# Two chunks of a gated delta rule at once, with the attention of the same mixer moved under its convolved products

## The diff under test

The order of the even mixer's products becomes `q`, `k`, `va`, `z1`, `c`, `z0`. The attention's units run beside `z1` and `c` (finer steps are given to both), and scores are taken for two heads at a time. Where the mask was 0 or a large negative number and the exponentials were multiplied by the count of patterns, the mask now holds the logarithm of the count. The squares of q and k are summed one convolved tile at a time, beside the convolution. Once the products are done, chunks 0 and 2 of the delta rule run in one generator and chunks 1 and 3 in a second, which starts ten steps later; each has buffers (`Rule`) and four PSUM banks of its own. The state still passes from chunk to chunk. Squares and the gate are taken inside the rule, chunk by chunk, and the gate now comes before the norm's factor. The attention's half of the mixer's output is turned and split at the start of the rule, and the rule's half beside the first steps of the output product. Some fp32 products with 64 moving columns, here and in the odd mixer, take 128, whose second half the next head overwrites.

```diff
         if l == 0:
             w = a["even_w_in"][0]
-            tiles = by_cols(w, 8, 1536, 1536) + by_rows(w, 8, 3072, 260) + by_rows(w, 8, 3332, 260)
-            tiles += by_cols(w, 8, 0, 1024) + by_rows(w, 8, 1024, 512) + out(a["even_w_out"][0], 8)
+            tiles = by_cols(w, 8, 0, 1024) + by_rows(w, 8, 1024, 512) + by_rows(w, 8, 3332, 260)
+            tiles += by_cols(w, 8, 1536, 1536) + by_rows(w, 8, 3072, 260) + out(a["even_w_out"][0], 8)
...
-def pe_cols(q, M, n, tag, f0, x, nk, ready, ring, freed, after=None):
+def pe_cols(q, M, n, tag, f0, x, nk, ready, ring, freed, after=None, fine=False):
...
+            if fine and j:
+                q.advance()
...
-            if u["times"] is not None:
-                v = sb[x % len(sb)][:, 0:W]
-                q.wait_ge("at_e", n, x)
-                q.e.tensor_tensor_reduce(v, v, u["times"], 1.0, 0.0, ALU.mult, ALU.add,
-                                         M.st_l[:, c:c + 1]).then_inc(*q.up("at_l", n, x))
...
+class Rule:
+
+
+    def __init__(self, blocks):
+        (self.KD, self.QDT, self.Dm, self.DT, self.Am, self.AT, self.KT, self.QT, self.Xi, self.XX, self.QK,
+         self.junk) = blocks
+        self.LT, self.Y, self.WT, self.VN = self.Dm, self.KT, self.QT, self.DT
...
-        self.OA, self.OB = (X[:, y:y + 2048].rearrange("p (m d) -> p m d", m=4) for y in (6144, 4096))
-        self.AM = A[:, 18432:18944]
+        self.OA = A[:, 0:2048].rearrange("p (f s) -> p f s", s=S)
+        self.OB = X[:, 6144:8192].rearrange("p (m d) -> p m d", m=4)
+        at = (14336, 14848, 15360, 15872, 0, 512, 1024, 1536), (16384, 16896, 17408, 17920, 2048, 2560, 3072, 3584)
+        self.O = [[R[:, y:y + S] for y in ys] for ys in at]
         M.small = M.SM0
...
+        self.rules = (Rule([X[:, 512 * i:512 * (i + 1)] for i in range(11)] + [M.scr[3]]),
+                      Rule([A[:, 2048 + 512 * i:2560 + 512 * i] for i in range(8)] + M.scr[0:3] + [M.scr[4]]))
+        self.ST = M.scr[8]
         self.bufs = (M.scr[0:4], M.scr[4:7])
...
-                scale_heads(q, n, g, self.OA[:, i, :], bank, r, 8)
+                v = self.OA[:, :, i * P:(i + 1) * P].rearrange("p f (h d) -> p f h d", d=64)
+                r4 = r.rearrange("p (f h) -> p f h", h=2).unsqueeze(3).broadcast_to((P, 4, 2, 64))
+                q.e.tensor_tensor(v, bank[:, :].rearrange("p (f h d) -> p f h d", h=2, d=64), r4,
+                                  ALU.mult).then_inc(*q.up("at_done", n, g))
             for h in range(8):
                 r0 = 64 * (h % 2)
-                out.append(dict(i=i, group=i, slot=h, needs=(), beside=1, wide=64, then=None, add=None, chosen=None,
+                out.append(dict(i=i, group=i, slot=h, needs=(), beside=2, wide=128 if h < 7 else 64,
+                                then=None, add=None, chosen=None,
                                 q=[x[r0:r0 + 64, h // 2, i * P:(i + 1) * P] for x in self.QA],
                                 k=lambda W, r0=r0, h=h: [x[r0:r0 + 64, h // 2, 0:W] for x in self.KA],
-                                mask=self.AM[:, 512 - W:512], times=self.ke(E_CM + 512 - W, W),
+                                mask=self.ke(E_CM + 512 - W, W),
                                 ready=[("qk_lo", n, "k", 3)],
                                 vready=[("va_a", n, 2), ("va_d", n, 3)],
...
+def squares_act(q, E, n, j):
+
+    if 0 <= j < 8:
+        q.wait_ge("c_ev_d" if j % 2 else "c_ev_a", n, j)
+        if j:
+            q.wait_ge("nm_d", n, "r", j - 1)
+        q.e.activation(E.SQ, E.QKV[:, :, j * P:(j + 1) * P], ACT.Square).then_inc(*q.up("nm_a", n, j))
+
+
+def squares_dve(q, E, n, j):
+    if 0 <= j < 8:
+        q.wait_ge("nm_a", n, j)
+        q.e.tensor_reduce(E.Q3[:, :, j], E.SQ, AX, ALU.add).then_inc(*q.up("nm_d", n, "r", j))
+
...
-def delta_pe(q, M, E, n, ring):
+def delta_pe(q, M, E, n, chunks, R, ring):
...
+        q.wait_ge("nm_p" if c > 1 else "nm_d", n, c)
...
-def delta_act(q, M, E, n):
+def delta_act(q, M, E, n, chunks, R):
...
+        q.wait_ge("d_a", c, "ob")
+        if c > 1:
+            q.wait_ge("os_d", n, "r", c - 2)
+        e.activation(R.junk, E.OB[:, c, :], ACT.Square).then_inc(*q.up("os_a", n, c))
...
+    def squares(c):
+        q.wait_ge("os_a", n, c)
+        e.tensor_reduce(E.OS[:, c * 4:(c + 1) * 4], heads(R.junk), AX, ALU.add).then_inc(*q.up("os_d", n, "r", c))
+
+    for c in chunks:
+        if c > 1:
+            squares(c - 2)
...
+    def gated(c):
+        q.wait_ge("os_a", n, c)
+        q.wait_ge("z_a", n, 0, c)
+        q.wait_ge("z_a", n, 1, c)
+        e.tensor_tensor(E.OB[:, c, :], E.OB[:, c, :], E.ZB[:, c, :], ALU.mult).then_inc(*q.up("o_n", n, c))
+
+    for c in chunks:
+        if c > 1:
+            gated(c - 2)
...
+def turned_heads(q, M, E, n, ring):
+    for f in range(4):
+        b, old = M.take(("o_tp", n, f), ring.next(), ("o_lo", n, f))
+        q.wait_ge("at_done", n, 3)
+        if old:
+            q.wait_ge(*old)
+        for m in range(4):
+            mm = q.e.transpose(M.banks[b][:, m * P:(m + 1) * P], E.OA[:, f, m * P:(m + 1) * P], M.IDN)
+        mm.then_inc(*q.up("o_tp", n, f))
+        yield
+def turned_rule(q, M, E, n):
+    yield
+    yield
+    pe_turn(q, M, n, "o_tp", lambda m, f: E.OB[:, m, (f - 4) * P:(f - 3) * P], lambda m: (("os_d", n, "o", m),),
+            list(zip(range(4, 8), (2, 3, 6, 7))), lambda f: ("o_lo", n, f))
+def rounded(q, M, E, n, f):
+    q.wait_ge("o_tp", n, f)
+    q.e.mul(E.O[0][f], M.ps("o_tp", n, f)[:, :], 1.0 if f < 4 else M.cp(C_HNORM)).then_inc(*q.up("o_hi", n, f))
+def rest(q, M, E, n, f):
+    q.wait_ge("o_hi", n, f)
+    q.e.scalar_tensor_tensor(E.O[1][f], M.ps("o_tp", n, f)[:, :], 1.0 if f < 4 else M.cp(C_HNORM), E.O[0][f].bitcast(F32),
+                             ALU.mult, ALU.subtract).then_inc(*q.up("o_lo", n, f))
+def split_heads(split, q, M, E, n):
+    for f in range(4):
+        split(q, M, E, n, f)
+        yield
+def split_rule(split, q, M, E, n):
+    yield
+    yield
+    for f in range(4, 8):
+        split(q, M, E, n, f)
+def late(g, steps=10):
+    yield from idle(steps)
+    yield from g
 def even_pe(q, M, n):
     E, x, xr = M.even, (M.XH, M.XL), x_ready(n)
-    ring, side = Ring(range(6)), Ring((6, 7))
-
-    def turn(j):
-        if j >= 2:
-            conv_turn_pe(q, M, n, j - 2, side, (("c_out", n, j - 2),))
-    first_cols(q, M, n, x, [("c", 0), ("c", 2)], ring, lambda tag, f: ("c_tap", n, f, 0), turn)
-    for j in range(4, 12, 2):
-        pe_cols(q, M, n, "c", j, x, 8, xr, ring, lambda f: ("c_tap", n, f, 0), turn)
-    turn(12)
-    turn(13)
-    pe_rows(q, M, n, "z0", x, 8, 260, xr, ring, lambda m: ("z_a", n, 0, m))
-    pe_rows(q, M, n, "z1", x, 8, 260, xr, ring, lambda m: ("gt_d", n, "gt", m))
-    q.along(gates_pe(q, M, E, n, side))
-    for j in range(0, 4, 2):
-        pe_cols(q, M, n, "q", j, x, 8, xr, ring, lambda f: ("qk_lo", n, "q", f))
+    ring = Ring(range(8))
+    first_cols(q, M, n, x, [("q", 0), ("q", 2)], ring, lambda tag, f: ("qk_lo", n, tag, f))
     for j in range(0, 4, 2):
         pe_cols(q, M, n, "k", j, x, 8, xr, ring, lambda f: ("qk_lo", n, "k", f))
-    pe_rows(q, M, n, "va", x, 8, 512, xr, ring, lambda m: ("va_d" if m % 2 else "va_a", n, m))
+    pe_rows(q, M, n, "va", M.XF, 8, 512, xr, ring, lambda m: ("va_d" if m % 2 else "va_a", n, m))
+    q.along(at_pe(q, M, n, E.units(n), E.bufs, Ring((4, 5)), Ring((6,)), Ring((7,))), "units")
+    pe_rows(q, M, n, "z1", M.XF, 8, 260, xr, Ring(range(4)), lambda m: ("gt_d", n, "gt", m), fine=True)
+    ring, side = Ring((0, 1, 2)), Ring((3,))
+    q.along(gates_pe(q, M, E, n, side))
+    def turn(j):
+        if j >= 0:
+            conv_turn_pe(q, M, n, j, side, (("c_out", n, j),), E.conv)
+    for j in range(0, 12, 2):
+        pe_cols(q, M, n, "c", j, x, 8, xr, ring, lambda f: ("c_tap", n, f, 0), lambda f: turn(f - 3), fine=True)
+    q.finish("units")
+    q.along(conv_end((lambda j: turn(9) if j == 10 else None), turn))
+    pe_rows(q, M, n, "z0", M.XF, 8, 260, xr, Ring(range(4, 8)), lambda m: ("z_a", n, 0, m), fine=True)
     q.finish()
-    q.along(delta_pe(q, M, E, n, Ring((4, 5, 6, 7))))
-    for _ in at_pe(q, M, n, E.units(n), E.bufs, Ring((0, 1)), Ring((2,)), Ring((3,))):
-        q.advance(2)
+    rings = Ring(range(4)), Ring(range(4, 8))
+    q.along(turned_heads(q, M, E, n, rings[1]))
+    q.along(delta_pe(q, M, E, n, (0, 2), E.rules[0], rings[0]))
+    q.along(late(delta_pe(q, M, E, n, (1, 3), E.rules[1], rings[1])))
     q.finish()
-
-    def src(m, f):
-        return (E.OB if f > 3 else E.OA)[:, m, f % 4 * P:(f % 4 + 1) * P]
-    o = M.halves(2048, 8)
-    pe_turn(q, M, n, "o_tp", src, lambda m: (("o_n", n, m), ("at_done", n, m)), [(f, f) for f in range(8)],
-            lambda f: ("o_lo", n, f))
-    out_pe(q, M, n, o, lambda k: ("o_lo", n, k))
+    q.along(turned_rule(q, M, E, n))
+    out_pe(q, M, n, E.O, lambda k: ("o_lo", n, k))
+def conv_end(conv, turn):
+    for j in (10, 11):
+        conv(j)
+        yield
```

(229 more changed lines are left out.)

153 lines of the change are left out of this document (56 added, 97 removed).

## The program it belongs to

```python
def even_mixer(u, ...):                       # u: 512 x 1024
    proj = u @ w_in                           # 3*512 + 4*512 + 8 columns
    qa, ka, va, qkv_b, z, beta_raw, a_raw = split(proj)
    o_a = dilated_window_attention(qa, ka, va)          # 8 heads of 64; three patterns merged
    qkv_b = silu(causal_dwconv(qkv_b, conv_w))          # 4 taps, 1536 channels
    g = -exp(a_log) * softplus(a_raw + dt_bias)
    o_b = gated_delta_rule(l2norm(qb), l2norm(kb), vb, g, sigmoid(beta_raw))   # 4 heads of 128
    o_b = rmsnorm(o_b, head_norm_w) * silu(z)
    return concat([o_a, o_b]) @ w_out

# the delta rule, per chunk of rows (128 in the kernel)
a_mat = strict(k_beta @ k.T * decay);  T = inverse(I + a_mat)
u, w  = T @ (v * beta), T @ (k_beta * exp(gc))
v_new = u - w @ state
o     = q_dec @ state + tril(q @ k.T * decay) @ v_new
state = state * exp(g_last) + k_dec.T @ v_new
```

## Where the time went without the edit

| what | us |
|---|---|
| time, median of three runs | 3903.17 |
| the profiled execution's own time | 3904.32 |
| its span | 3902.5 |
| TensorE busy in the span | 3715.5 (95%) |
| VectorE, ScalarE, GpSimd busy | 1694.7, 1363.4, 273.5 |
| attention and rule, 562 to 780 us: scores on TensorE (L864, widths 256, 384, 512) | 11.7 + 6.8 + 8.4 |
| same stretch: the rule on TensorE (L1151, L1156, L1167, L1216, L1220, L1231, L1234) | 141.8 |
| TensorE busy in 540 to 560, 560 to 580, 780 to 800 us | 20.00, 12.31, 11.12 |
| TensorE busy in 400 to 420, 420 to 440, 460 to 480 us | 18.15, 19.82, 16.37 |

### Its profile

How to read it: one execution, slowest core, us unless ns; L and a number is a source line. 1 busy time by engine, 2 the same in 40 slices (tenths; PEclk the granted TensorE clock), 3 DMA queues, 4 the chain that set the end, 5 groups by cost and what they waited for, 6 DMA issues and landing times.

```text
span 3902.5 us, 45283 instructions
## 1 busy us (share of the span) xinstructions
PE 3715.5 (95%) x18784; PEld 3118.2 (80%) x18784; DVE 1694.7 (43%) x3024; ACT 1363.4 (35%) x2366; POOL 273.5 (7%) x252
## 2 busy tenths in 40 slices
PE   7999998899999999999789999898999998899999
PEld 6888877778888888887678888776888877678887
DVE  3332545453324332643734333665433337654332
ACT  3322432242324222534334223344422234454221
POOL 0000002210000000002800000111000001100000
PEclk9999998999999999999799999997999999899999
DMA  4332320023333332322023332210233322003332
GB/s 132 97 97 88 85 79 1 5 88 97 97 97 97 98 97 86 98 77 71 1 65 98 97 97 84 67 59 1 63 96 97 97 75 64 28 17 92 97 97 86
DMA packets 235979, 299.31 MB, mean 77 GB/s; under 512 B 10240, under 2 KB 180352, under 8 KB 235776
## 3 DMA queue, kind: packets, MB, share of 16 engines
q1 hardware_dynamic: 235632, 295.71, 25.4%
q10 hardware_dynamic: 144, 0.72, 0.1%
HBM read 294.29 MB, written 2.10 MB: 76 GB/s over the span
## 4 chain that ended last, share of the span: by engine, by line
PE 82%; DVE 10%; ACT 5%; issue 2%; POOL 1%; DMA 0%; SPq 0%; DVEq 0%; ACTq 0%; POOLq 0%
PE ps L315 13%; PE ps L317 13%; PE ps L316 13%; PE ps L351 7%; PE ps L353 6%; PE ps L352 6%; PE ps L583 3%; PE ps L584 3%; PE ps L582 3%; PE ps L899 2%; PE ps L864 2%; PE ps L1151 2%; PE ps L885 1%; PE ps L646 1%; PE ps L648 1%
## 5 line engine op out<-in xcount | busy, mean ns | idle before, releaser
L271 DVE TENSOR_TENSOR r_WS<-f_W,r_WS 128x1024 fp32r<-128x1024 f32 (+2 forms) x561 | 650.1, 1199 | 499.3 <-ACT r_WS L262 499.3
L315 PE MATMUL ps<-r_X,r_WS 128*128 128x512 f32 x2208 | 861.9, 390 | 3.1 <-DVE r_WS L271 3.1
L317 PE MATMUL ps<-r_X,r_WS 128*128 128x512 f32 x2208 | 859.4, 389 | 0.0
L316 PE MATMUL ps<-r_X,r_WS 128*128 128x512 f32 x2208 | 859.1, 389 | 0.0
L262 ACT CAST r_WS<-f_W 128x1024 fp32r<-128x1024 f32 (+2 forms) x561 | 548.9, 1028 | 400.8 <-DMA f_W<-in_ffn_w_down 203.9
L315 PEld LDWEIGHTS ps<-r_X,r_WS 128*128 128x128 f32 x2208 | 414.5, 188 | 88.1 <-DVE r_WS L271 3.5
L317 PEld LDWEIGHTS ps<-r_X,r_WS 128*128 128x128 f32 x2208 | 414.5, 188 | 86.5
L316 PEld LDWEIGHTS ps<-r_X,r_WS 128*128 128x128 f32 x2208 | 414.6, 188 | 85.5
L727 DVE TENSOR_TENSOR f_AR<-ps,f_AR 128x512 f32<-128x512 f32 x132 | 91.3, 691 | 801.6 <-PE ps L317 760.3
L714 ACT CAST r_AR<-f_AR 128x512 fp32r<-128x512 f32 x132 | 82.0, 621 | 802.0 <-DVE f_AR L727 802.0
L351 PE MATMUL ps<-r_WS,r_AR 128*128 128x512 f32 x688 | 268.4, 390 | 5.8 <-DVE r_AR L2496 2.9
(11 more groups left out here) (320 smaller groups left out, 5104.4 us busy)
## 6 DMA issues: line engine op xcount, KB each, us to landing
f_W<-in_ffn_w_gate SPq DMA_DIRECT2D x88, 512.0 KB, 3.8
f_W<-in_ffn_w_up SPq DMA_DIRECT2D x88, 512.0 KB, 3.7
f_W<-in_ffn_w_down SPq DMA_DIRECT2D x88, 512.0 KB, 3.7
f_W<-in_w_gate_up SPq DMA_DIRECT2D x88, 512.0 KB, 3.5
f_W<-in_w_down SPq DMA_DIRECT2D x44, 512.0 KB, 3.8
f_W<-in_odd_w_in SPq DMA_DIRECT2D x40, 512.0 KB, 3.7
f_W<-in_even_w_in SPq DMA_DIRECT2D x24, 512.0 KB, 3.7
f_W<-in_w_in SPq DMA_DIRECT2D x20, 512.0 KB, 3.6
```

Source lines behind the costliest of these rows:

```text
L271: q.e.tensor_tensor(l, M.raw_of(t), h.bitcast(F32), ALU.subtract).then_inc(*q.up("w_lo", t))
L315: q.e.matmul(bank, wh[:, k - k0, js], x[0][:, k, :], start=(k == 0), stop=False)
L316: q.e.matmul(bank, wh[:, k - k0, js], x[1][:, k, :], start=False, stop=False)
L317: mm = q.e.matmul(bank, wl[:, k - k0, js], x[0][:, k, :], start=False, stop=(k == nk - 1))
```

## Timing with the edit

The edit saved 1.3% of the run time.

The changed kernel takes 3851.26 us (median of four runs, 3848.41 to 3854.61) against 3902.99 us before: a ratio of 0.9868 with a 95% interval of 0.9851 to 0.9885, a gain of 51.7 us. The forecast was 3865 us (3843 to 3888), a gain of 38 us.

The account below looks back on a forecast made before the run. TensorE was nearest its limit but held by the delta rule's chain through ScalarE or VectorE. 235 us become 62 + 135 + 3 = 200 us, a gain of 35, a better clock perhaps adding some; predicted 3865 us, range 3843 to 3888.

Parts of the forecast that it names:

- That step of the forecast: Delta rule: with two chunks at once, one's copies hide behind the other's products; 135 us allowed with start and end.
- the 110 us of TensorE work: Delta rule without the attention: its 142 us of measured TensorE work becomes about 110 us at the undisturbed levels' pace.
- The feared case: Delta rule: program order makes the chunks wait for each other, 198 us for four, 3931 us in all; chance of slower 0.08.
- the attention filled some of what the rule's chain left free: Delta rule before: levels start 4.65 us apart, instructions take TensorE 2.05 and about 0.96 us; attention fills some of the rest.
- The products' stretch: Even mixer's convolved products: taking in 67.6 us of attention with some 6 us of TensorE idle, they grow by about 62 us.
- The term for the scores: Attention moved under the convolved products: its scores take 26.9 us of TensorE, part of the 67.6 us.
- The other term: Convolved products: they have only some 6 us of TensorE idle to take in the attention's work.
- The tail: After the delta rule: mostly 19.48 us of waits go under the output product's attention half; 3 us are left.
- The odd mixer's wider products: Odd mixer: wider products, with the multiplication by counts leaving VectorE, are worth 5 us at most either way.
- its sum of 35: Even mixer, products' end to output product: 235 us become 62 + 135 + 3 = 200 us, a gain of 35 us.

## Looking back

### Why the forecast held, and what was wrong in it

**The main cause is the second chunk.** With the four chunks one after another and all else as changed, the kernel takes 3889.9 us, with two at once 3851.3 us: 38.7 us against a whole gain of 51.7. (Undone one by one, the parts do not add up: three of them cost 55.1 us singly and 47.5 us together.) The rule by itself takes 165.5 us one chunk at a time and 128.2 us in pairs, for the same instructions. Alone, a chunk leaves TensorE waiting for ScalarE's copies, 0.68 us in every level, and longer where it starts and ends: 28.7 us for ScalarE and 40.3 us in all. In pairs the waits for ScalarE are down to 9.4 us and all idle time to 18.6 us; the queue stays fuller, and the mean granted clock is 0.99 instead of 0.94. Of the waits that are left, those for GpSimd's masks have grown, from 4.2 to 7.0 us. That step of the forecast, that one chunk's copies hide behind the other's products and four chunks take 135 us, was right and 7 us too careful, and the 110 us of TensorE work that it counted for the rule came out at 109.6. The feared case, that two chunks would wait for each other and still take 198 us, did not come; no run shows the 198 us: chunks one at a time, without the attention, took 165.5.

**The attention was filling next to no gaps before.** The forecast said that the attention filled some of what the rule's chain left free. The trace before shows otherwise in the levels (timeline of TensorE, one level of the rule with an attention unit in it):

```profile
599.05 1.16 PE L1151 MATMUL ps<-f_X,f_WR 128*128 128x128 f32 x8 [0.68 <-ACT f_X L1244]
600.05 1.06 PE L1151 MATMUL ps<-f_WR,f_X 128*128 128x128 f32 x8
601.03 0.62 PE L864 MATMUL ps<-r_AR 64*128 64x256 f32 x3
601.58 0.33 PE L885 MATMUL ps<-f_KC,f_AR 128*128 128x128 f32 x1
601.75 0.33 PE L899 MATMUL ps<-f_AR 128*128 128x64 f32 x2
601.92 1.11 PE L1151 MATMUL ps<-f_WR,f_X 128*128 128x128 f32 x8
603.70 1.16 PE L1151 MATMUL ps<-f_X,f_WR 128*128 128x128 f32 x8 [0.68 <-ACT f_X L1244]
```

The unit (601.03 to 601.92, 0.89 us) stands between a level's last product and the next level's first, where there is no wait. The wait, 0.68 us, comes after that first product and is still there. The level takes 4.65 us with the unit and 3.83 us in the kernel that runs chunks singly without attention: the unit costs 0.82 us, nearly its full length. The whole stretch shows the same. In the kernel with the attention under the products, but chunks single, scores single and the tail after the rule as before, the rule takes 159.1 us where it took 215.3 with the attention in it: 56 us less. The products ahead of it end 59.5 us later. TensorE's idle time in the rule is 38.3 us without the attention and was 33.9 us with it, so the attention had filled some 4 us. Taking it out of the rule gave about as much as putting it elsewhere cost: the output product began at 795.0 us, against 794.3 before, and the kernel took 3898.8 us, 0.9993 of before (0.9983 to 1.0002). And run ahead of the products by itself, in the kernel with two chunks at once, the attention cost only 3.4 us more than beside them, within the spread: TensorE is busy in it for 43.6 of 50 us.

**The products' stretch was mis-sized, in two terms that partly cancelled.** The forecast added 62 us: 67.6 us of TensorE work of the attention, less 6 us that would fit into idle time. The stretch grew by 54.3 us, and that the two numbers lie so near is luck. TensorE's busy time in it grew by only 45.0 us (171.8 to 216.8), as the windows of the stretch show, first before, then after:

```profile
385.00:562.50 177.50, 171.84 (x973) 150.26 (x971) 96.32 (x151) 76.94 (x130) 2.59 (x2) 0.99 0.33 94
```

```profile
385.00:616.70 231.70, 216.83 (x1311) 186.00 (x1310) 124.88 (x245) 122.13 (x229) 8.48 (x5) 0.98 0.27 77
```

The term for the scores, 26.9 us, was read at a mean clock of 0.89 and overlooked that the change takes two heads at a time: six products now take the 0.62 us of three, and the scores take 12.0 us of TensorE. With scores of one head they took 23.9 us and the kernel 3858.9 us, 7.6 us more. This is what the Trainium skill describes on "TensorEngine Tiling (Array Packing)", under Theoretical Speedup: for a small dimension of 64 or less it gives a tiling factor of 2 and a speedup of up to 2. The trace agrees, six in 0.62 us against three. The other term failed the other way: the products took nothing of the attention into their idle time. That time did not shrink by 6 us but rose from 5.7 to 14.9 us, with waits of 3.5 us for the maxima of the scores, 3.8 us for the convolution's taps and 3.9 us at the turns of the convolved tiles.

**The tail** was put at 3 us, and that was right: the output product starts 0.15 us after the start of the rule's last product, with 1.9 us of turns and a wait of 1.3 us inside it. With squares, gate and turns after the rule again the kernel took 3860.1 us, 8.8 us more; less than the 16.5 us of the old tail, since that tail took 13.9 us there, the rule itself ends 2.9 us sooner without that work in it, and 3.2 us are paid inside the output product otherwise. The 19.48 us that the forecast read as the old tail begin at 766.2 us, while the rule's products still ran, up to 777.8 us; the tail proper was 16.5 us.

**The odd mixer's wider products**, put at 5 us at most either way together with the multiplication by counts that left VectorE, gave 3.9 us: with 64 columns back the kernel took 3855.1 us, and those products' stretch 115.6 us instead of 110.9, at a granted clock of 0.74 instead of 0.87 in one and the same window.

So the forecast of 38 us was short by 14, and its sum of 35 by some 17. In the profiled runs the products' stretch gave 7.7 us more than forecast, the rule 6.7 and the odd mixer 5.1; 3.2 us go off, as the stretch before was taken as 235 us, up to 797, where the output product began at 794.3. That adds up to 51.3 us, near the 52.6 us between the two spans. Of the rule's 37.3 us, 21.7 are idle time that went; how the other 15.6 us divide between the clock and the fuller queue was not tried, as both come with the second chunk. The distance of ten steps between the chunks was not varied. The multiplication by counts and the sums of squares beside the convolution were not undone by themselves either; the run with single chunks, single scores and the old tail, which keeps both, bounds them, as it is no faster than the kernel before clear of noise.

### What to carry to other kernels

Where an engine works through its instructions in order, a chain is filled by work that stands in its waits, not by work that stands beside it: look up the one instruction that waits, and see whether the other work is issued just ahead of it. Here a second, shifted copy of the same chain did this, since its steps fell into the gaps of the first (idle time 40.3 to 18.6 us); an attention unit put where there was no wait cost 0.82 of its 0.89 us. Before a stage is moved under another, see whether TensorE is busy in it alone: here it was for 43.6 of 50 us, and the place of the stage changed the time by 3.4 us of 3851, within the spread.

### What was not expected of the hardware

- Score products of two heads on different halves of the rows: six in 0.62 us, as long as three of one head.
- Products with 128 moving columns in place of 64 take hardly longer, 276 against 264 ns each in the attention of the kernel after. In the odd mixer the stretch was some 5 us shorter with them, at a higher granted clock (0.87 against 0.74 in one window); why the clock is higher was not tried.
- With chunks one at a time, 24 instructions behind a wait take 3.16 us from the first start to the last end. With two chunks in turn and no wait, 24 start within 2.73 us (681.10 to 683.83 us), at the same granted clock of 1.00.
